# The order of two ScalarE operations in an attention step: exponentials of the next step, then the cast of this step's turned probabilities

## The edit

In ScalarE's program of a step, the call that makes the exponentials of step s + 1 now stands ahead of the call that casts the turned probabilities of step s, and not behind it. This holds for every step of every head pair. The waits of both operations are as before: the exponentials wait for VectorE's maxima of step s + 1, the cast waits for TensorE's transposes of step s. The other engines' programs are as they were.

```diff
@@ -1566,9 +1566,9 @@
                         values_high(nxt, SPLIT_AT[s])
                     if s >= 2:
                         divide(s - 2)
-                    probs_high(s)
                     if not last or s + 1 < STEPS:
                         exponentials(steps, s + 1)
+                    probs_high(s)
                     if s >= 1:
                         second_part(s - 1)
                     if s < filled and s % STEPS in CHUNK_AT:
```

## What the kernel has to compute

```python
def _branch_attention(q, k_cat, v_cat, slopes, window, dilation):
    ...
    sc = jnp.einsum("bnqrhe,bnkrhe->bnrhqk", qb, k_cat).astype(jnp.float32)
    ...
    sc = jnp.where(valid[:, None, None], sc + bias, -jnp.inf)
    m = jnp.max(sc, axis=-1, keepdims=True)
    p = jnp.exp(sc - m)
    den = jnp.sum(p, axis=-1, keepdims=True)
    o = jnp.einsum("bnrhqk,bnkrhe->bnqrhe", p / den, v_cat.astype(jnp.float32))
    lse = (m + jnp.log(den))[..., 0]
    ...
def _dilated_attention(x, w_q, w_o, shared, slopes):
    ...
    for (window, dil), (k_cat, v_cat) in zip(DILATED_GROUPS, shared):
        o, l = _branch_attention(q, k_cat, v_cat, slopes, window, dil)
    ...
    wts = jax.nn.softmax(jnp.stack(lses), axis=0)
    o = jnp.sum(wts[..., None] * jnp.stack(outs), axis=0)
    return o.reshape(b, s, D_MODEL).astype(x.dtype) @ w_o
```

## Where the time went without the edit

| | |
|---|---|
| time, median of 3 runs | 2411.61 us (2409.51 to 2412.0) |
| the profiled execution, its time and its span | 2410.78 us, 2409.0 us |
| granted TensorE clock, mean of the span | 0.976 |
| TensorE busy | 2277.0 us (95%) |
| VectorE busy | 1490.9 us (62%) |
| ScalarE busy | 939.1 us (39%) |
| GpSimd busy | 500.7 us (21%) |
| exponentials (L1591) | 128, 100.0 us, mean 781 ns |
| maxima with bias (L2139) | 128, 96.5 us, mean 754 ns |
| low part of the turned probabilities (L2154) | 128, 96.9 us, mean 757 ns, after 83.8 us of idle time |
| cast of the turned probabilities (L1541) | 128, from 1118.5 to 1623.8 us |

### Profiler output for the unedited kernel

How to read it: one execution, slowest core, us unless ns; L and a number is a source line. 1 busy time by engine, 2 the same in 40 slices (tenths; PEclk the granted TensorE clock), 3 DMA queues, 4 the chain that set the end, 5 groups by cost and what they waited for, 6 DMA issues and landing times.

```text
span 2409.0 us, 31916 instructions
## 1 busy us (share of the span) xinstructions
PE 2277.0 (95%) x10792; PEld 1894.6 (79%) x10792; DVE 1490.9 (62%) x2212; ACT 939.1 (39%) x1706; POOL 500.7 (21%) x431
## 2 busy tenths in 40 slices
PE   6999996999999999988999999979789999999997
PEld 5888785788888888867888888867668888888886
DVE  5333317766667667787656666662486666666768
ACT  3111115332323244554555555562442323323443
POOL 1000007423232101241000000000563323320103
PEclk9999997999999999999999999999889999999999
DMA  4111210333333387535333233213023333337764
GB/s 132 52 53 44 61 53 1 101 101 111 112 105 97 119 272 246 194 110 157 80 80 69 66 76 74 57 45 114 27 76 113 110 101 97 101 106 260 250 228 162
DMA packets 240243, 265.57 MB, mean 110 GB/s; under 512 B 18016, under 2 KB 157280, under 8 KB 238048
## 3 DMA queue, kind: packets, MB, share of 16 engines
q1 hardware_dynamic: 237152, 252.25, 34.7%
q10 hardware_dynamic: 2944, 11.53, 1.3%
HBM read 189.81 MB, written 48.76 MB: 99 GB/s over the span
## 4 chain that ended last, share of the span: by engine, by line
PE 84%; DVE 6%; issue 4%; ACT 2%; POOL 2%; DMA 1%; SPq 0%; DVEq 0%; POOLq 0%; ACTq 0%
PE banks L931 35%; PE banks L982 15%; PE banks L782 11%; PE banks L1027 8%; PE banks L871 7%; PE banks L1075 2%; PE banks L1063 2%; PE banks L1089 2%; PE banks L1101 1%; PE banks L1154 1%; POOL rstd L2259 1%; PE banks L821 1%; DVE down_split L1850 1%; ACT scores L1591 1%; DVE bias L2122 1%
## 5 line engine op out<-in xcount | busy, mean ns | idle before, releaser
L931 PE MATMUL banks<-xb,up_split 128*128 128x512 f32 x3696 | 846.1, 391 | 11.1 <-DVE xb L1692 11.1
L931 PEld LDWEIGHTS banks<-xb,up_split 128*128 128x128 f32 x3696 | 698.2, 189 | 157.0 <-issue 11.7
L982 PE MATMUL banks<-down_split 128*128 128x512 f32 x1848 | 422.3, 390 | 3.3 <-DVE down_split L1850 2.3
L982 PEld LDWEIGHTS banks<-down_split 128*128 128x128 f32 x1848 | 345.7, 188 | 78.0 <-DVE down_split L1850 6.6
L1850 DVE TENSOR_TENSOR down_split<-down_raw,down_split 128x1024 fp32r<-128x1024 f32 x154 | 199.2, 1293 | 102.7 <-ACT down_split L1382 102.4
L1382 ACT CAST down_split<-down_raw 128x1024 fp32r<-128x1024 f32 x154 | 162.0, 1053 | 211.3 <-PE banks L982 171.6
L1751 DVE TENSOR_TENSOR up_split<-sums,up_split 128x512 fp32r<-128x512 f32 x176 | 155.4, 885 | 129.3 <-ACT up_split L1282 129.2
L1027 PE MATMUL banks<-x_hi,w_second 128*128 128x512 f32 x672 | 196.9, 407 | 0.0
L2375 POOL TENSOR_TENSOR sums<-raw_up 128x512 f32<-128x512 f32 x88 | 118.8, 1352 | 368.2 <-DVE up_split L1751 165.4
L782 PE MATMUL banks<-x_hi,w_first 128*128 128x512 f32 x768 | 184.4, 392 | 7.8 <-DVE x_lo L1655 7.8
L782 PEld LDWEIGHTS banks<-x_hi,w_first 128*128 128x128 f32 x768 | 145.0, 189 | 38.4 <-issue 5.7
(11 more groups left out here) (163 smaller groups left out, 3208.6 us busy)
## 6 DMA issues: line engine op xcount, KB each, us to landing
raw_up<-in_ffn_in_w SPq DMA_DIRECT2D x88, 512.0 KB, 5.2
down_raw<-in_ffn_out_w SPq DMA_DIRECT2D x154, 256.0 KB, 3.4
down_raw<-hid_spill SPq DMA_DIRECT2D x154, 256.0 KB, 4.1
hid_spill<-hid_mix SPq DMA_DIRECT2D x110, 256.0 KB, 2.5
down_second<-in_ffn_out_w SPq DMA_DIRECT2D x66, 256.0 KB, 3.1
k_stack<-k_parts SPq DMA_DIRECT2D x32, 512.0 KB, 6.3
raw_first<-in_conv_in_w SPq DMA_DIRECT2D x24, 512.0 KB, 3.8
hid_spill<-hid SPq DMA_DIRECT2D x44, 256.0 KB, 2.4
```

What stands on the lines that cost most here:

```text
L931: mm = pe.matmul(bank(b_out), up_split[:, p, a, q * P:(q + 1) * P], xb[:, RIGHT_OF[p], b, q, :], start=(i == 0), stop=(i == len(passes) - 1))
L982: mm = pe.matmul(bank(b_out), side[:, a, 0, i * P:(i + 1) * P], side[:, b, 1, :], start=(p in (M3, M5, M1, M2) and first and j == 0), stop ...
```

## Forecast, written ahead of the run

The prediction took attention as nearly full on TensorE except in the last head pair. Losses of 22 us in seven pairs and 6 us in the last, less about 3 us of slack, gave +25 us: 2436 us, range 2420 to 2455.

## Measured

The edit cost 2.0% of the run time.

| | before | after |
|---|---|---|
| time, median | 2411.81 us | 2458.48 us |
| ratio, 95% interval | | 1.0197, 1.018 to 1.0215 |
| span of the profiled execution | 2409.0 us | 2455.6 us |
| mean granted TensorE clock | 0.976 | 0.976 |
| TensorE busy | 2277.0 us | 2291.0 us |

The changed kernel is slower by 47 us. The clock is the same and the operations are as long as they were; the time is lost in waits, and nearly all of it in the attention. From the first o_sum to the 113th (seven pairs) it took 453.4 us before and 493.9 us after, 40.5 us more; from there to the 128th (the last pair) 50.0 and 55.9 us, 5.9 us more. TensorE's busy sum is 14.0 us larger with the same 10792 matmuls; no run here shows what that consists of.

What follows compares the result with a forecast made beforehand.

Steps and rivals of the forecast that it cites:

- the mechanism: Attention: VectorE's maxima, exponentials, cast, low part and o_sum form one series, so in long steps the fold waits longer for o_sum.
- the sign: Whole kernel: slower, chance 0.90; within 0.2% had 0.06 and faster 0.04.
- the number of losing steps in the first seven pairs: Some four steps in sixteen, the last two or so of each head; 28 steps in seven pairs.
- the sum: Whole kernel: 22 us in seven pairs and 6 us in the last, about 3 us taken back by slack: +25 us.
- two overlaps: Attention steps: cast beside maxima, then exponentials (1.15 us) beside VectorE's low part (1.09 us); both said to end.
- the other side of the prediction: Attention: earlier transposes close TensorE's 0.9 us idle per pair and long steps have hidden slack, about 2406 us; faster 0.04.
- a losing step: First seven pairs, long steps near a head's end: each loses 0.8 us; the cast in the step read moves 1.0 us.
- Short steps have room to spare: Attention's short steps: ScalarE and VectorE keep up with TensorE, so no loss was counted there in the first seven pairs.
- 3 us of slack: TensorE's slack takes back about 3 us of the summed losses.
- The last pair loses 0.4 us in each of 16 steps, 6 us.: No projection work hides the cast's 0.72 us delay; some returns as o_sum no longer waits for ScalarE's copy.

## Review

### Why the prediction was wrong: the mechanism and the sign held, the number of losing steps in the first seven pairs did not, and the wait for the maxima was not in the sum

The main cause: with the exponentials of the next step in front of the cast, the cast must wait for VectorE's maxima and then for the exponentials, and as VectorE's low part of the turned probabilities waits for the cast, the two engines work one behind the other and no longer side by side. In a step of 896 keys the maxima (1.21 us), exponentials (1.15 us), cast (0.89 us) and low part (1.09 us) followed each other almost without a gap and made the step 4.59 us, counted between the starts of two o_sum (the sum of the halves of an output, which TensorE's fold waits for), where it took 4.01 us before. VectorE's idle time ahead of the low part rose from 83.8 to 199.0 us, the waits for o_sum ahead of TensorE's fold matmuls from 18.2 to 51.1 us, and the kernel from 2411.81 to 2458.48 us, 47 us, with the same granted clock of 0.976.

Point by point:

- *The change makes it slower, because two overlaps are lost.* Right. Cutting the exponentials to 128 keys (0.40 us each, not 0.78 us) in both orders brought the difference between the orders from 47 down to 25 us, and in the step of 896 keys 0.75 us of exponentials less made the step 0.74 us shorter. That TensorE could pick up idle time through earlier exponentials, the other side of the prediction, did not happen: TensorE was busy 59.84 of 65 us, where it had been 64.13.
- *The exponentials put in front move the cast, the low part, o_sum and the fold by about 1.0 us in the step of 896 keys that was read; a losing step is put at 0.8 us.* The cast did move by 0.98 us against the start of the maxima, but the step grew by 0.58 us only, from 4.01 to 4.59 us: o_sum no longer waited for ScalarE's copy behind the exponentials, which gave back 0.23 us, and the maxima started 0.15 us sooner behind o_sum. The prediction had allowed for that copy in the last pair alone. That step was also a lenient one. Its maxima ended 0.2 us before the cast began, so waiting for them cost nothing. In other steps VectorE first splits a projection or a weight chunk and is late with the maxima. In the step ahead of it, of 768 keys, the cast of the kernel before began at 1367.43 and the maxima ended at 1368.13 (the record behind them included), so the change costs the wait and the exponentials. The wait for the maxima alone, with the order of the two operations left as before, made the kernel 0.77% (19 us) slower, 18.3 us of it in the first seven pairs by the starts of o_sum. This part of the price was not in the sum.
- *Short steps have room to spare; four steps in sixteen, the last two or so of each head, lose 0.8 us; that is 22 us in seven pairs, less 3 us of slack.* This is the step that failed: the seven pairs lost 40.5 us. A pair has sixteen steps between starts of o_sum; count those of its first head, of 128 to 1024 keys, as 0 to 7 and those of its second as 8 to 15. In the fourth pair step 7 lost 0.85 us, step 12 0.73, step 13 1.15, step 6 0.55, step 14 0.58, step 15 0.26, steps 2, 3 and 10 together 1.67 us, step 5 0.12, and step 4 gave 0.45 us back: 5.5 us in all, and not 3.2. With the new order in the steps of 640 keys and more alone, eight in sixteen and not four, that pair lost 5.2 us, 0.65 us a step, and the kernel 1.62% (39 us). With it in the short steps alone the kernel lost 0.13% (3 us): three steps of 384 and 512 keys in a pair did lose 0.4 to 0.6 us each, but most is given back in the next longer step, so that putting them at nothing was nearly right in the sum and not in the steps. What TensorE's slack took back was not measured by itself.
- *The last pair loses 0.4 us in each of 16 steps, 6 us.* The sum was right: 5.9 us, from 50.0 to 55.9 us. As a step's price 0.4 us was a mean at best: one step lost 1.10 us, several about 0.2 us or nothing, and one gave back 0.16 us, so part of the agreement is luck.
- *What else could hold the exponentials?* That TensorE's fold and ScalarE's scaling of the finished output ahead of them keep them back was ruled out: with the exponentials in front of the scaling as well, the kernel was 2.59% slower than before, 15 us more than with the change alone. The exponentials still began right behind the maxima in the step of 896 keys, 1.26 us behind their start in both kernels, and the scaling now stood in the series too; the step of 896 keys grew from 4.59 to 4.79 us.

The split of the 47 us into 19 us for the wait and the rest for the exponentials' own time is a difference of whole kernels, not of parts that must add up. The two halves of the steps gave 3 and 39 us, which is close to the sum.

Two statements of the Trainium skill bear on this. "ScalarE: Activation LUTs", in its rules for kernel authors, budgets an ACTIVATE with a [128,1] bias operand at about 0.3 us plus 0.83 ns an element. An estimate from it is 1.15 us for 1024 and 0.41 us for 128 elements; the traces agree, with 1.15 and 0.40 us. "TensorE: Matmul & The Clock Gate", in its part on what happens when a matmul is issued, says that TensorE is the only engine that reorders. The traces agree as far as they go: with the exponentials ahead of the scaling too, ScalarE stood idle for 2.26 us before them, and the scaling, whose fold had been made meanwhile at 1401.67, came only behind them at 1403.94.

### What to carry to other kernels

When two engines hand work back and forth, write down for each order what runs beside what: an operation that stands in a series across both engines counts there with its whole time (exponentials 0.75 us shorter made the step 0.74 us shorter). Putting it there costs less where the old order had a wait of its own that goes away (0.58 us for exponentials of 1.15 us in one step), and the wait ahead of it costs again in the steps where its input is late (19 us of 47 us here). Size such a term from several steps, and above all from those in which the input is late, and not from one that is easy to read. A short list of start-to-start intervals of one operation, over a full period, shows at once which steps lose and which give back.

### What was not expected of the hardware and the schedule

With the new order in the short steps alone, their loss was nearly repaid by a single longer step: 4.58 and 3.74 us where 3.96 and 3.30 had been, then 3.17 us in place of 4.08 us, with TensorE at full clock (1.00). In these three steps TensorE was busy 11.34 of 11.34 us before and 11.49 of 11.49 us with the new order in the short steps alone. It had other work all the while, so a later o_sum cost next to nothing. In the next three steps, of 768 to 1024 keys, it was busy 13.24 of 13.24 us before and 13.21 of 14.76 us in the changed kernel, and the difference was lost. A loss in one step of a pipeline is thus not lost in the sum where a later step has room; in the steps of 768 keys and more of the changed kernel none gave any back.
